# A decoder layer on one core: a twentieth home in two pieces, the dense side steps placed by a table, and an f32 ending

## The chip, the core and the metric

One core of a Trainium2 chip runs the whole layer. The metric is device time in microseconds, the median of the runs. TensorE (PE) multiplies matrices, VectorE (DVE), ScalarE (ACT) and GpSimd (POOL) work on tiles, SyncE (SP) issues most DMAs. Each engine walks its own program in order and waits on semaphores for the others.

## The reference

The layer takes x of 256 tokens by 1024, and a memory of 256 rows:

```python
h = rmsnorm(x, g_mix[l])
proj = h @ w_in[l]          # da_q, da_k, da_v, hg_q, hg_f, hg_i, hg_g, ca_q, gates
y_a = diff_attention(...)   # 4 heads, ALiBi, two softmaxes subtracted with lam
y_b = hgrn2(...)            # gated linear recurrence in chunks, 4 heads
y_c = cross_attention(...)  # keys and values from rmsnorm(mem) @ w_mem_kv
merged = (gt[:, :, 0] * (y_a @ w_branch[l, 0])
          + gt[:, :, 1] * (y_b @ w_branch[l, 1])
          + gt[:, :, 2] * (y_c @ w_branch[l, 2]))
x = x + merged @ w_out[l]
x = x + grouped_moe(rmsnorm(x, g_ffn[l]), ...)   # 16 experts, 2 per token, from one of 4 groups
return rmsnorm(x, g_final)
```

All inputs and outputs are f32. Each expert has three matrices of 1024 by 512.

## The kernel before, in words

**The dense stage.** The projections are 24 JOBS of up to four parts (one part is one chunk of weights, 128 x 1024). A chunk arrives in f32 in a ring of slots. ScalarE rounds it to w_hi (`split_chunk`, L677), and VectorE (odd chunks) or POOL (even chunks, in two halves) subtracts to get w_lo (`split_rest`, L459). The activations are split the same way (act_hi, act_lo). TensorE then forms hi·hi + hi·lo + lo·hi in its fast f32r format: 24 matmuls of 256 columns in a part whose result is wanted transposed (L1002 to L1004), 12 of 512 columns in the others (L1010 to L1012). Job 0, hg_f, runs its parts in order of the chunks' arrival (`rows`, L989).

`schedule()` writes one list, ORDER, that all engines walk. After each part stands the split of the chunk four parts ahead, and then side steps: the small work of the three mixers. `side_work(n - 1)` lists those of a job, and `schedule` spreads the list over the parts of the next job:

```python
beside = side_work(n - 1) if n else []
share = -(-len(beside) // PARTS[n])
...
order += [("side", *w) for w in beside[q * share:(q + 1) * share]]
```

Side steps on TensorE with their partners on VectorE are: `hg_p(level)`, the nine levels of the recurrence (TensorE waits for hg_ready and multiplies at L1044 or, for level 0, L1046; VectorE masks at L1609, multiplies at L1466 to L1468, signals at L1614 and adds at L1617); `da_s`, `da_t`, `da_o` of each head (scores at L1079; VectorE adds the bias at L1636, ScalarE takes the exponentials, VectorE normalises from L1647; transposes at L1088, values, and VectorE copies o_da out at L1661); `hg_o`, `hg_n`, `hg_y` (output, norm, gated result; hg_n begins at L1552 and L1553); `ca_*` for cross attention; `mem_t`, `mem_root`, `mem_row` for the memory's rows and roots.

**The start.** TensorE runs ten warm-up matmuls (L921) and transposes x through PSUM (L928). SP issues the load of rows_mix, then x, then the first unit's four chunks (L499) with three small rows loads between. ScalarE turns the transposed x into act_hi (L687) and then the first chunk into w_hi. VectorE's `mean_root` of x (a bit trick and three Newton steps, L1400 to L1408) stands behind job 0's splits.

**The expert stage.** Tokens are gathered into 64 slots per expert, experts run as 8 PAIRS. The weights are 96 HALVES of 1 MB each, loaded in order of use into 19 HOMES (places in SBUF that the dense stage has left); half j frees its home for half j + 19. The 19th home (SPARE) is made of two pieces. TensorE works in f32: `enter` (gate and up, L1287) and `leave` (down, L1300), each matmul on 64 columns for one expert, the two experts of a pair in turn, 512 columns wide. ScalarE copies a_t (L876) and scales the result to down_hi (L868), VectorE makes down_lo (L1810), TensorE scatters hi and lo back to the tokens (L1320, L1321), and VectorE adds to x (`add_scatter`, L1803).

**The end.** `finish` squares x on ScalarE (L893), sums, takes the root by three Newton steps on VectorE (v_x at L1868, L1400 to L1408), scales (L1872, ScalarE L899), and stores.

## Time and profile before

| | |
|---|---|
| median of 3 runs | 522.2 us (521.93 to 522.88) |
| the profiled execution's own time | 523.74 us |
| its span, first to last instruction | 522.0 us |
| mean granted TensorE clock | 0.987 |
| busy: PE, DVE, ACT, POOL | 499.0, 259.5, 199.0, 125.7 us |
| bytes moved by DMA | 149.27 MB |

The span runs from the first to the last instruction of the core; the device time holds a little more. Busy times are sums over the whole span, and stages differ: the dense stage lasts to about 293 us, where the filler and gather matmuls begin, and the expert stage takes the rest. The granted clock is the share of full speed that TensorE was given.

### The profile page before, as it was taken

The page shows a single profiled execution, that of the slowest core. Times are in us where ns is not written, and L with a number is a line of the kernel's source. Part 1 is how long each engine was busy: PE and PEld are TensorE (multiplying, and loading weights), DVE is VectorE, ACT ScalarE, POOL GpSimd, SP SyncE. Part 2 cuts the span into 40 slices and gives each one's busy share as a digit, 9 for nine tenths or more (in the row PEclk, how much of TensorE's full clock was granted, in tenths as well). Part 3 has the DMA queues.
Part 4 walks back from the last instruction along what each step waited for, and adds up shares of the span by engine and source line. Part 5 has one row for each costly group of instructions (what it writes and reads, how often), then busy time and mean ns, then how long its engine had stood idle before and what let it go on. Part 6 is the DMA issues. An engine that isn't in the chain of part 4 may idle for free.

```text
span 522.0 us, 7350 instructions
## 1 busy us (share of the span) xinstructions
PE 499.0 (96%) x2898; PEld 339.3 (65%) x2898; DVE 259.5 (50%) x471; ACT 199.0 (38%) x318; POOL 125.7 (24%) x119
## 2 busy tenths in 40 slices
PE   7999999998999899999999999999999999999991
PEld 6988799878988788888888863363336333634340
DVE  2877775588456966853673551221222122213135
ACT  5657533433443667755444630131013101310013
POOL 7645353332333444333444000000000000000000
PEclk9999999998999999999999999999999999999996
DMA  8998444444044444448669978999999999999962
GB/s 309 369 343 295 162 162 162 164 160 162 1 162 163 161 162 160 162 161 293 264 235 395 393 268 363 418 422 420 419 420 422 419 419 420 422 420 420 419 259 85
DMA packets 38448, 149.27 MB, mean 286 GB/s; under 512 B 3692, under 2 KB 4104, under 8 KB 27016
## 3 DMA queue, kind: packets, MB, share of 16 engines
q1 hardware_dynamic: 38408, 148.74, 72.9%
q8 instruction: 25, 0.41, 0.3%
q14 instruction: 15, 0.12, 0.1%
HBM read 147.68 MB, written 1.05 MB: 285 GB/s over the span
## 4 chain that ended last, share of the span: by engine, by line
PE 86%; DVE 8%; ACT 2%; issue 2%; POOL 1%; ACTq 0%; DVEq 0%; POOLq 0%
PE bank L1287 21%; PE bank L1300 11%; PE bank L1010 9%; PE bank L1012 9%; PE bank L1011 9%; PE bank L1266 3%; PE bank L1002 3%; PE bank L1003 3%; PE bank L1004 3%; PE bank L989 2%; PE bank L1320 1%; DVE w_lo L459 1%; PE bank L1044 1%; PE bank L1161 1%; PE bank L1321 1%
## 5 line engine op out<-in xcount | busy, mean ns | idle before, releaser
L459 POOL TENSOR_TENSOR w_lo<-slot,w_hi 128x512 fp32r<-128x512 f32 x84 | 114.4, 1383 | 156.2 <-ACT w_hi L677 156.2
L677 ACT ACTIVATE w_hi<-slot 128x1024 fp32r<-128x1024 f32 x84 | 88.4, 1058 | 92.6 <-PE bank L1012 62.5
L1287 PE MATMUL bank<-slot,picked 128*64 128x512 f32 x432 | 111.7, 593 | 1.0 <-issue 1.0
L1287 PEld LDWEIGHTS bank<-slot,picked 128*64 128x64 f32 x432 | 36.2, 137 | 64.2 <-issue 63.9
L459 DVE TENSOR_TENSOR w_lo<-slot,w_hi 128x1024 fp32r<-128x1024 f32 x42 | 58.5, 1395 | 30.6 <-ACT w_hi L677 29.5
L1010 PE MATMUL bank<-w_hi,act_hi 128*128 128x512 f32 x176 | 71.6, 407 | 0.9 <-DVE w_lo L459 0.9
L1012 PE MATMUL bank<-w_hi,act_lo 128*128 128x512 f32 x176 | 68.8, 391 | 0.0
L1011 PE MATMUL bank<-w_lo,act_hi 128*128 128x512 f32 x176 | 68.6, 390 | 0.0
L1300 PE MATMUL bank<-slot,a_t 128*64 128x512 f32 x216 | 56.9, 595 | 0.5 <-ACT a_t L876 0.5
L1810 DVE SCALAR_TENSOR_TENSOR down_lo<-bank,small,down_hi 128x512 fp32r<-128x512 f32 x16 | 12.0, 751 | 61.6 <-ACT down_hi L868 61.6
L1010 PEld LDWEIGHTS bank<-w_hi,act_hi 128*128 128x128 f32 x176 | 33.1, 188 | 7.6 <-issue 1.4
L1012 PEld LDWEIGHTS bank<-w_hi,act_lo 128*128 128x128 f32 x176 | 33.0, 188 | 7.2
L1011 PEld LDWEIGHTS bank<-w_lo,act_hi 128*128 128x128 f32 x176 | 33.2, 188 | 6.2
L1002 PE MATMUL bank<-act_hi,w_hi 128*128 128x256 f32 x128 | 36.9, 288 | 0.1
L1003 PE MATMUL bank<-act_lo,w_hi 128*128 128x256 f32 x128 | 36.2, 283 | 0.0
L1004 PE MATMUL bank<-act_hi,w_lo 128*128 128x256 f32 x128 | 36.2, 283 | 0.0
L1300 PEld LDWEIGHTS bank<-slot,a_t 128*64 128x64 f32 x216 | 17.3, 137 | 26.1 <-issue 25.1
L868 ACT ACTIVATE down_hi<-bank,small 128x512 fp32r<-128x512 f32 x16 | 11.0, 688 | 51.5 <-PE bank L1300 51.5
L876 ACT ACTIVATE a_t<-bank 128x512 f32<-128x512 f32 x8 | 4.8, 598 | 63.6 <-PE bank L1345 63.6
L1825 DVE TENSOR_TENSOR sig<-bank,sig 128x512 f32<-128x512 f32 x8 | 5.5, 692 | 44.4 <-ACT sig L874 44.4
L1828 DVE TENSOR_TENSOR sig<-bank,sig 128x512 f32<-128x512 f32 x8 | 5.5, 692 | 43.1 <-PE bank L1287 43.1
L1002 PEld LDWEIGHTS bank<-act_hi,w_hi 128*128 128x128 f32 x128 | 24.5, 191 | 0.9 <-issue 0.7
(285 smaller groups left out, 838.3 us busy)
## 6 DMA issues: line engine op xcount, KB each, us to landing
slot<-in_w_exp_up_dram SPq DMA_DIRECT2D x28, 1024.0 KB, 19.2
slot<-in_w_in_dram SPq DMA_DIRECT2D x13, 2048.0 KB, 9.1
slot<-in_w_exp_down_dram SPq DMA_DIRECT2D x26, 1024.0 KB, 19.8
slot<-in_w_exp_gate_dram SPq DMA_DIRECT2D x25, 1024.0 KB, 17.4
slot<-in_w_branch_dram SPq DMA_DIRECT2D x3, 2048.0 KB, 7.5
slot<-in_w_mem_kv_dram SPq DMA_DIRECT2D x2, 2048.0 KB, 7.9
slot<-in_w_out_dram SPq DMA_DIRECT2D x2, 2048.0 KB, 7.9
slot_half<-in_w_exp_down_dram SPq DMA_DIRECT2D x4, 1024.0 KB, 23.3
```

The lines of the kernel that those rows point to most:

```text
L459: last = eng.tensor_tensor(lo[:, rows, :], src[:, rows, :], hi[:, rows, :], ALU.subtract)
L677: act.activation(w_hi[g % 4][:, :].rearrange(as_, n=width), src, ACT.Copy).then_inc(hi_ready, 1)
L1002: pe.matmul(dst, hi[:, k, :], x_hi[:, k, :], start=(k == 0), stop=False)
L1003: pe.matmul(dst, hi[:, k, :], x_lo[:, k, :], start=False, stop=False)
L1004: last = pe.matmul(dst, lo[:, k, :], x_hi[:, k, :], start=False, stop=(k == KT - 1))
L1010: pe.matmul(b[t][:, :], t_hi, hi[:, i, :], start=(k == 0), stop=False)
L1011: pe.matmul(b[t][:, :], t_hi, lo[:, i, :], start=False, stop=False)
L1012: last = pe.matmul(b[t][:, :], t_lo, hi[:, i, :], start=False, stop=(k == kn - 1))
L1266: last = pe.matmul(dst, part[:, t, k * P:(k + 1) * P], hot_s[:, t, :], start=(t == 0 and part is xn_hi), stop=(t == TT - 1 and part is xn_lo))
L1287: last = pe.matmul(b[e * SLOTS:(e + 1) * SLOTS, :], picked[:, k, s0 + e * SLOTS:s0 + (e + 1) * SLOTS], ws[e][j], start=(k == 0), stop=(k = ...
L1300: last = pe.matmul(bank[2 + c][e * SLOTS:(e + 1) * SLOTS, :], a_t[:, k, e * SLOTS:(e + 1) * SLOTS], ws[e][j][:, c * 512:(c + 1) * 512], st ...
L1810: dve.scalar_tensor_tensor(down_lo[:, cols], bank[2 + c][:, :], w_slot[p % 2], down_hi[:, cols].bitcast(F32), ALU.mult, ALU.subtract)\
```

## The change

1. **Start.** WARM goes from 10 to 6 warm-up matmuls; three (AGAIN) stand behind the transposes of x. rows_mix and the three rows loads are issued by ScalarE's queue, x first by SP. VectorE casts chunk 0 to w_hi. In job 0, lo·hi of chunk q - 1 runs behind hi·hi and hi·lo of chunk q. For chunks 4 to 7 VectorE and POOL change roles (`by_dve`).
2. **Side steps.** `side_work` is replaced by the table BESIDE, which gives for (job, part) the steps behind it. From job 13 on the steps stand where they stood. Moved are hg_p(0) to hg_p(8) from 3.2, 4.0, 5.1, 6.0, 7.0, 7.1, 8.0, 8.1, 9.0 to 3.3, 4.1, 4.3, 5.2, 6.1, 6.3, 7.1, 8.0, 8.2; da_s(0) to da_s(3) from 7.2, 8.2, 9.2, 10.2 to 7.0, 8.1, 9.1, 10.1; da_t from 8.3, 9.3, 10.3, 11.2 to 8.1, 9.1, 10.1, 11.1 (ahead of the next da_s); da_o from 9.1, 10.1, 11.1, 12.1 to 8.3, 9.3, 10.2, 11.3; hg_n(0) from 11.0 to 10.3 and the others with it; mem_root from 3.1 to 5.1, mem_row from 5.0 to 6.0; x's root goes into job 0 (0.2).
3. **A twentieth home.** `once`, two pieces at 136 and 180 KiB of each partition, holds half 0 only; the other 95 halves go round the 19 homes. It is loaded tenth, behind merged_ready 4. One half (20) instead of two (19, 20) is loaded in quarters.
4. **f32 ending.** In the last pair, the last 512 columns of down (c = 1) are made in two pieces of 256 columns in two banks; ScalarE scales one and VectorE the other into `late`; the scatter is one f32 matmul per token tile instead of hi and lo.
5. **Final root.** ScalarE's Sqrt (its table loaded at the head of `finish`), VectorE's reciprocal and one Newton step take the place of the bit trick and three steps.

```diff
-WARM = 10
+WARM = 6
+AGAIN = 3
...
+BESIDE = {
+    (0, 1): [("gains", 0)], (0, 2): [("x_root", 0)],
...
+    (6, 0): [("mem_row", 0)], (6, 1): hg(4), (6, 3): hg(5),
+    (7, 0): [("da_s", 0)], (7, 1): hg(6),
...
-            order += [("side", *w) for w in beside[q * share:(q + 1) * share]]
+            for what, k in BESIDE.get((n, q), []):
+                order.append(("read", 0, 0) if what == "read_f" else ("side", what, k))
...
+        once = [at_("once0", 136, SLOT // 4), at_("once1", 180, SLOT // 4)]
...
+        def by_dve(g):
+
+            return g % 2 if g // 4 != 1 else 1 - g % 2
...
-            sp.dma_start(rows_mix[0:KT, :], g_mix.rearrange("l (k p) -> (l k) p", p=P)).then_inc(mix_loaded, 16)
...
+                order = list(range(HALVES))
+                if isinstance(r, int):
+
+                    order = order[1:SPARE + 1] + [0] + order[SPARE + 1:]
+                for k in order:
+                    if k == 0:
+
+                        sp.wait_ge(*((merged_ready, 4) if isinstance(r, int) else (scat_read, r * (4 * PAIRS))))
...
+            for _ in range(AGAIN):
+                pe.matmul(bank[0][:, 0:P], ident[:, :], ident[:, :], start=True, stop=True)
...
+                    if q > 0:
+                        rows_lo(q - 1).then_inc(chunk_used, 1)
...
+                        pieces = [(bank[2 + c], c * 512, 512)]
+                        if p == PAIRS - 1 and c == 1:
+
+                            pieces = [(bank[3], 512, 256), (bank[0], 768, 256)]
...
+                    if apart:
+
+                        pe.wait_ge(down_hi_ready, i * 2 + 2)
+                        pe.matmul(dst, token.bitcast(F32), late[:, :], start=True, stop=True)\
+                            .then_inc(scat_done, 1)
+                        continue
...
+            dve.tensor_copy(w_hi[0][:, :].rearrange(as_, n=width), src).then_inc(first_hi_ready, 1)
...
+                    dve.tensor_scalar(late[:, 256:512], bank[0][:, 0:256], w_slot[p % 2], None,
+                                      ALU.mult).then_inc(down_read, 1)
...
-                root_of_tokens(v_x, y_x, n_x, root_ready)
+                dve.scalar_tensor_tensor(v_x, ss_half[:, 2:4], 1.0 / D, ss_x, ALU.mult, ALU.add)\
+                    .then_inc(mean_ready, 1)
...
+                then(dve.reciprocal(y_x, n_x))
```

On TensorE, at the first part of job 0 (w_hi_62 and w_lo_66 belong to chunk 0, w_hi_63 to chunk 1), before:

```order
L989 MATMUL bank<-act_hi,w_hi_62 128x256 [waits turned_read,hi_ready]
L989 MATMUL bank<-act_hi,w_hi_62 128x256 x7
L989 MATMUL bank<-act_lo,w_hi_62 128x256 [waits rest_read]
L989 MATMUL bank<-act_lo,w_hi_62 128x256 x7
L989 MATMUL bank<-act_hi,w_lo_66 128x256 [waits lo_ready_pool]
L989 MATMUL bank<-act_hi,w_lo_66 128x256 x7
L989 MATMUL bank<-act_hi,w_hi_63 128x256 [waits turned_read,hi_ready]
L989 MATMUL bank<-act_hi,w_hi_63 128x256 x7
```

and now:

```order
L947 MATMUL bank<-ident 128x128 x3
L1007 MATMUL bank<-act_hi,w_hi_62 128x256 [waits turned_read,first_hi_ready]
L1007 MATMUL bank<-act_hi,w_hi_62 128x256 x7
L1007 MATMUL bank<-act_lo,w_hi_62 128x256 [waits rest_read]
L1007 MATMUL bank<-act_lo,w_hi_62 128x256 x7
L1007 MATMUL bank<-act_hi,w_hi_63 128x256 [waits turned_read,hi_ready]
L1007 MATMUL bank<-act_hi,w_hi_63 128x256 x7
L1007 MATMUL bank<-act_lo,w_hi_63 128x256 [waits rest_read]
L1007 MATMUL bank<-act_lo,w_hi_63 128x256 x7
L1007 MATMUL bank<-act_hi,w_lo_66 128x256 [waits lo_ready_pool]
L1007 MATMUL bank<-act_hi,w_lo_66 128x256 x7
```

The lo·hi matmuls of chunk 0 (w_lo_66) moved behind the hi parts of chunk 1, and the first matmul waits for first_hi_ready, VectorE's cast, in place of ScalarE's hi_ready.

On VectorE, in job 11, where the output of the third head of differential attention (o_da) is copied out and hg_n starts (tmp is its square, the reduce its sum), before:

```order
L459 TENSOR_TENSOR w_lo_69<-slot_52,w_hi_65 128x1024 [waits hi_ready]
L1621 COPY o_hg<-bank 128x512 [waits hgo_done]
L1552 TENSOR_TENSOR tmp<-o_hg 128x1024 [waits hgo_read]
L1553 TENSOR_REDUCE small<-tmp 128x8 [waits dve_step]
L459 TENSOR_TENSOR w_lo_67<-slot_49,w_hi_63 128x1024 [waits hi_ready,dve_step]
L1661 COPY o_da<-bank 128x2x128 [waits dao_done]
L1418 TENSOR_SCALAR small<-small 128x8
```

and now:

```order
L1700 SCALAR_TENSOR_TENSOR p_da<-p_da,small 128x128 [waits dve_step]
L1700 SCALAR_TENSOR_TENSOR p_da<-p_da,small 128x256
L1705 COPY o_da<-bank 128x2x128 [waits dao_done]
L459 TENSOR_TENSOR w_lo_69<-slot_52,w_hi_65 128x1024 [waits hi_ready]
L1587 TENSOR_TENSOR tmp<-o_hg 128x1024 [waits hgo_read]
L1588 TENSOR_REDUCE small<-tmp 128x8 [waits dve_step]
L1454 TENSOR_SCALAR small<-small 128x8 [waits dve_step]
```

The copy of o_da, behind which the transposes of da_t(3) wait on TensorE, moved ahead of the w_lo and the two passes of hg_n.

On TensorE, in the last leave (slot_55, slot_56 and slot_half_57 hold halves of down for the two experts), before:

```order
L1274 REGISTER_ALU [waits home18_loaded]
L1300 MATMUL bank<-slot_half_57,a_t 64x512 [waits home0_loaded]
L1300 MATMUL bank<-slot_54,a_t 64x512
L1300 MATMUL bank<-slot_half_57,a_t 64x512
L1300 MATMUL bank<-slot_54,a_t 64x512
```

and now, where the columns from 512 on are two pieces of 256:

```order
L1330 MATMUL bank<-slot_56,a_t 64x512 [waits home18_loaded,home17_loaded]
L1330 MATMUL bank<-slot_half_57,a_t 64x512
L1330 MATMUL bank<-slot_56,a_t 64x512
L1330 MATMUL bank<-slot_half_57,a_t 64x512
L1330 MATMUL bank<-slot_56,a_t 64x256 x2
L1330 MATMUL bank<-slot_half_57,a_t 64x256 x2
L1330 MATMUL bank<-slot_56,a_t 64x256 x2
L1330 MATMUL bank<-slot_half_57,a_t 64x256 x2
```

Before, the two experts take turns at every matmul; now each of the second four places holds two matmuls of one expert.

## Rows read from the trace of the kernel before

**Rows 1.** Windows: us; PE, PEld, DVE, ACT, POOL busy; granted clock, DMA share, GB/s.

```profile
104.00:182.00 78.00, 73.75 (x543) 64.24 (x540) 56.11 (x107) 34.98 (x65) 27.93 (x20) 0.98 0.38 135
117.00:130.00 13.00, 11.29 (x126) 10.82 (x126) 11.12 (x18) 5.27 (x11) 3.05 (x2) 0.87 0.46 161
316.00:494.00 178.00, 176.61 (x864) 72.39 (x860) 44.36 (x77) 28.67 (x53) 0.00 (x0) 1.00 1.01 421
```

**Rows 2.** TensorE's waits: waiter <- releaser: us in all, times, longest.

```profile
PE bank L1044 <- DVEq L1614: 2.7, 2, 1.7
...
PE bank L1088 <- DVE o_da L1661: 1.5, 1, 1.5
...
PE bank L1287 <- issue: 1.0, 1, 1.0
...
PE bank L1046 <- DVE mem_lo L1438: 1.0, 1, 1.0
...
PE bank L1010 <- DVE w_lo L459: 0.9, 1, 0.9
```

**Rows 3.** Timeline of the start: start us, us, engine, line, what [idle before].

```profile
0.80 0.41 SPq L480 DMA_DIRECT2D rows_mix<-in_g_mix_dram  x1
...
1.26 0.83 SPq L482 DMA_DIRECT2D x<-in_x_dram  x2
...
1.57 4.64 PE L921 MATMUL bank<-ident 128*128 128x128 f32 x20 [1.57 <-POOL ident L605]
...
7.93 0.84 ACT L687 ACTIVATE act_hi<-bank,small 128x256 fp32r<-128x256 f32 x2 [1.31 <-PE bank L928]
...
9.77 1.22 PE L989 MATMUL bank<-act_hi,w_hi 128*128 128x256 f32 x8 [1.28 <-ACT w_hi L677]
...
12.45 1.21 PE L989 MATMUL bank<-act_hi,w_lo 128*128 128x256 f32 x8 [0.52 <-POOL w_lo L459]
```

**Rows 4.** Source line L499, the four loads of the first unit.

```profile
DMA to landing us min/median/max: 5.2/5.8/7.2
```

**Rows 5.** Tile x in the first 10 us, its two loads.

```profile
DMA to landing us min/median/max: 3.4/3.9/4.3
```

**Rows 6.** Timeline of VectorE, 104 to 125 us.

```profile
104.45 0.69 DVE L1609 TENSOR_TENSOR pm<-bank,masks 128x512 f32<-128x512 f32 x1 [1.43 <-PE bank L1044]
...
105.86 1.79 DVE L1467 TENSOR_TENSOR qp_t<-qp_t,tot 128x512 f32<-128x512 f32 x1
...
108.29 0.69 DVE L1617 TENSOR_TENSOR at<-at,pm 128x512 f32<-128x512 f32 x1
...
113.46 1.02 DVE L1636 SCALAR_TENSOR_TENSOR p_da<-distance,bank 128x384 f32<-128x384 f32 x2 [0.46 <-PE bank L1079]
...
118.20 0.18 DVE L1647 RECIPROCAL small<-small 128x4 f32<-128x4 f32 x1 [1.93 <-ACT p_da L796]
...
124.93 0.69 DVE L1617 TENSOR_TENSOR at<-at,pm 128x512 f32<-128x512 f32 x1
```

**Rows 7.** Timeline of VectorE, the tail.

```profile
508.69 0.75 DVE L1810 SCALAR_TENSOR_TENSOR down_lo<-bank,small,down_hi 128x512 fp32r<-128x512 f32 x1 [0.90 <-ACT down_hi L868]
...
509.36 2.47 DVE L1803 TENSOR_TENSOR x<-x,bank 128x512 f32<-128x512 f32 x4
...
513.35 0.15 DVE L1868 SCALAR_TENSOR_TENSOR small<-small 128x2 f32<-128x2 f32 x1
...
515.56 1.41 DVE L1872 SCALAR_TENSOR_TENSOR final<-x,small,slot 128x512 f32<-128x512 f32 x2
```

**Rows 8.** Chain that ended last: start us, us, what, xcount.

```profile
16.71 5.94 PE bank L989 x48
...
295.45 4.51 PE bank L1161 x20
...
500.66 7.22 PE bank L1300 x32
```

**Rows 9.** Timeline of VectorE at 175 us.

```profile
175.05 0.42 DVE L1661 COPY o_da<-bank 128x256 f32<-128x256 f32 x1
```

More of the change, by code:

```diff
@@ new lines, in hg @@
+def hg(*levels):
+    return [("hg_p", level) for level in levels]
+BESIDE = {
+    (0, 1): [("gains", 0)], (0, 2): [("x_root", 0)],
+    (1, 0): [("lam_in", 0)], (1, 1): [("root", 0), ("lam", 0)], (1, 2): [("read_f", 0)],
+    (2, 0): [("mem_t", 0)], (2, 1): [("mem_t", 1)],
+    (3, 0): [("mem_squares", 0), ("mem_t", 2)], (3, 1): [("mem_t", 3)], (3, 3): hg(0),
+    (4, 1): hg(1), (4, 3): hg(2),
+    (5, 1): [("mem_root", 0)], (5, 2): hg(3),
+    (6, 0): [("mem_row", 0)], (6, 1): hg(4), (6, 3): hg(5),
+    (7, 0): [("da_s", 0)], (7, 1): hg(6),
+    (8, 0): hg(7), (8, 1): [("da_t", 0), ("da_s", 1)], (8, 2): hg(8), (8, 3): [("da_o", 0)],
+    (9, 0): [("hg_o", 0)], (9, 1): [("da_t", 1), ("da_s", 2)], (9, 2): [("hg_o", 1)], (9, 3): [("da_o", 1)],
+    (10, 1): [("da_t", 2), ("da_s", 3)], (10, 2): [("da_o", 2)], (10, 3): [("hg_n", 0)],
+    (11, 0): [("hg_n", 1)], (11, 1): [("da_t", 3)], (11, 2): [("hg_n", 2), ("hg_n", 3)], (11, 3): [("da_o", 3)],
+    (12, 0): [("hg_y", 0)], (12, 1): [("hg_y", 1)], (12, 2): [("ca_s", 0)],
+    (13, 0): [("ca_t", 0)], (13, 1): [("ca_s", 1)], (13, 2): [("da_n", 0)], (13, 3): [("da_n", 1)],
+    (14, 0): [("ca_o", 0), ("ca_t", 1)], (14, 1): [("ca_s", 2), ("da_n", 2)], (14, 2): [("da_n", 3)],
+    (15, 0): [("ca_o", 1), ("ca_t", 2)], (15, 1): [("ca_s", 3)],
+    (16, 0): [("ca_o", 2)], (16, 1): [("ca_t", 3)],
+    (17, 0): [("ca_o", 3)], (17, 1): [("da_y", 0)], (17, 2): [("da_y", 1)],
+    (21, 0): [("turn_merge", 0)], (22, 0): [("turn_merge", 1)],
+}
@@ L185, in schedule @@
     for n in range(NJ):
-        beside = side_work(n - 1) if n else []
-        share = -(-len(beside) // PARTS[n])
         early = JOBS[n][0] in BRANCH or JOBS[n][0].startswith("w_out")
@@ L430, in chunk_no, with lo_count, wait_lo, wait_hi @@
             return sum(PARTS[:n]) + q
+        def by_dve(g):
+            return g % 2 if g // 4 != 1 else 1 - g % 2
+        def lo_count(g):
+            return sum(by_dve(c) == by_dve(g) for c in range(g + 1))
+        def wait_lo(eng, g):
+            eng.wait_ge(lo_ready[by_dve(g)], lo_count(g))
+        def wait_hi(eng, g):
+            eng.wait_ge(*((hi_ready, g) if g > 0 else (first_hi_ready, 1)))
         def chunk_used_by(g):
@@ L500, in load_first @@
                     .then_inc(first_loaded[q], 16)
-            load_first(0)
-            for i, (g, n) in enumerate(((g_mem, KT), (g_ffn, KT), (lower, HEADS))):
-                sp.dma_start(rows[KT * i:KT * i + n, :], g.rearrange("l (k p) -> (l k) p", p=P))\
-                    .then_inc(rows_loaded, 16)
-            for q in range(1, 4):
+            for q in range(4):
                 load_first(q)
@@ L628, in _ @@
             for what, n, q in ORDER:
-                if what == "split" and chunk_no(n, q) % 2 == 0:
+                if what == "split" and not by_dve(chunk_no(n, q)):
                     split_rest(pool, n, q)
@@ L649, in _ @@
         def _(act):
+            act.dma_start(rows_mix[0:KT, :], g_mix.rearrange("l (k p) -> (l k) p", p=P)).then_inc(mix_loaded, 16)
+            for i, (g, n) in enumerate(((g_mem, KT), (g_ffn, KT), (lower, HEADS))):
+                act.dma_start(rows[KT * i:KT * i + n, :], g.rearrange("l (k p) -> (l k) p", p=P))\
+                    .then_inc(rows_loaded, 16)
             act.wait_ge(warm_ready, 1)
@@ L888, in finish @@
             def finish(before):
+                act.activation(warm, warm, ACT.Sqrt)
                 for n in range(4):
@@ L1571, in side @@
             def side(kind, k):
-                if kind == "lam":
+                if kind == "x_root":
+                    dve.wait_ge(squares_done, 2)
+                    mean_root(ss_x, r_x, r_ready)
+                elif kind == "root":
+                    dve.wait_ge(job_done, 1)
+                    dve.wait_ge(r_row_ready, 1)
+                    for h in range(HEADS):
+                        last = dve.tensor_tensor(f_t[:, h, :], first_out[h], r_row[:, :], ALU.mult)
+                    last.then_inc(row_scaled, 1)
+                elif kind == "lam":
                     dve.wait_ge(lam_exp, 2)
@@ L1692, in _ @@
             for what, n, k in ORDER:
-                if what == "split" and chunk_no(n, k) % 2 == 1:
+                if what == "split" and by_dve(chunk_no(n, k)):
                     split_rest(dve, n, k)
```

184 lines of the change are left out of this document (84 added, 100 removed).

## The prediction

> **What bounds the kernel now.** The profiled execution took 523.74 us with a span of 522.0, so 1.74 us lie around the span; the median of the runs shown is 522.2. The sum below is made as a difference on the profiled execution and set against the median, which puts the profiled run's own time at 1.5 us above it both before and after. I read three views first. In the busy times by stretch [rows 1] TensorE works 176.61 of 178 us in the expert stage while the DMA share is 1.01, and 73.75 of 78 us in the busiest part of the dense stage, where VectorE has 56.11. So TensorE sets the time, with the DMAs close behind it in the expert stage, and a change can win little more than TensorE's idle time, the time it spends at its lower clock, and the two ends of the program. The list of TensorE's waits [rows 2] gives the dense idle time by cause: 2.7 + 1.5 + 1.0 + 0.9 = 6.1 us, all on VectorE; the 1.0 us "issue" row lies in the expert stage at 493 us. The timelines of the start [rows 3] and of the tail [rows 7] show the ends.
>
> A wait costs a little more than its idle time: eight matmuls that run between waits take 1.21 us [rows 3], eight out of an unbroken run of 48 take 5.94/6 = 0.99 [rows 8], so each restart loses 0.2.
>
> **The start.** Before, the 20 warm-up passes last to 1.57 + 4.64 = 6.21, act_hi follows 1.72 later (7.93) and is done 0.84 later, at 8.77; the first real matmul waits until 9.77, since ScalarE makes w_hi of chunk 0 behind act_hi [rows 3]. After, 12 passes end at 1.57 + 12 x 0.232 = 4.35. x is SP's first issue, at 0.80 instead of 1.26 [rows 3], and its two tiles land 3.4 to 4.3 us behind their issues [rows 5], at 4.2 to 5.5. With the same 1.72 behind the landing act_hi could start between 6.4 and 7.2; I take 7.0, as the transposes of tile 0 still share the time in which tile 1 lands. VectorE makes w_hi meanwhile: the chunk is issued right behind x (at 2.1 before, at 1.65 after) and lands at least 5.2 later [rows 4], near 6.85 if the first of the four is the quickest. No row shows this cast; the nearest VectorE rows, of half its size, take 0.69 [rows 6], so it needs between 0.69 and 1.38 and ends at 7.55 to 8.25, beside act_hi (7.85). First matmul at 7.95, so **-1.8**. The slow end is a landing 0.9 later than taken, -0.9; the fast end the quickest cast, -2.1. The wait of 0.52 for POOL's w_lo at 12.45 [rows 3] goes, since lo·hi of a chunk now runs a part later: -0.52 and its restart -0.2. Start: **-2.5** (-1.6 to -2.8).
>
> The root of x on VectorE now runs inside job 0 instead of ahead of the loop, beside POOL's splits; its ten small steps are short alone. TensorE asks for the turned root two parts of 24 matmuls behind the end of job 0 (48 x 0.124 = 6.0 [rows 8]), so I take 0.2 of stall (0 to 1.6, if some of the steps wait for POOL as the slow row in [rows 6] does).
>
> **The table of side steps.** Four rows of TensorE's waits on VectorE go, five waits in all.
> - hg_p (2.7 in two waits [rows 2]): the first follows one part behind its predecessor, though VectorE needs from 104.45 to 108.98 for it (4.5 us) [rows 6]; in the table two parts lie between, 5.4 to 6 us (one part is 24 matmuls of 0.124 [rows 8], or 12 of twice the columns, a little less). The second was held behind da_s(0), whose softmax and the queue behind it run from 113.46 to 124.93 [rows 6]; now four parts and the hg_p between them lie between da_s(0)'s scores and this hg_p, some 12.3 us by my count of their matmuls, for the 11.5 and the handing over: a slack of about 0.6.
> - da_t(3) (1.5): the copy of o_da at 175.05 [rows 9] stood behind a w_lo and the first two passes of hg_n; it now stands ahead of them. What becomes later is hg_n, which nobody asks for until hg_y, four parts on; there I see a slack of about 0.3 and take 0.1 of stall.
> - L1046 (1.0): hg_p(0) was one part too soon behind VectorE's mem_lo; it goes a part later and a part is 2.7. The w_lo at L1010 (0.9) stood behind job 0's READ, in which VectorE waits for ScalarE; that READ moves behind the w_lo.
> Together -6.1, and -0.2 for each of five restarts: **-7.1**. Against it the stalls above and one at hg_p(7): **+0.4** (0.2 + 0.1 + 0.1; 0 to 2.0).
>
> **The clock.** In 117 to 130 us the granted clock was 0.87 on average [rows 1]. It has two levels, 2.4 and 1.2 GHz, so 13 x 0.13 / 0.5 = 3.4 us were at 1.2, right behind the two hg_p waits, and half of their work, 1.65 us, was lost. With the waits gone TensorE has no gap over 0.6 there: **-1.65** (0 if one wait stays).
>
> **The twentieth home.** Load k (from 20) is still freed by half k-19, as j freed j+19 before; 20 whole halves and a quarter of the next lie ready either way. From 316 to 494 the DMA share is 1.01 at 421 GB/s [rows 1], so what comes later is set by transfers that start with the first freed home, and this start moves with TensorE. **0** (down to -1.1, rival A). Its cover: if the pieces at 136 and 180 KiB were late, the first expert half would wait, but they are asked for after merged_ready 4, tens of us ahead.
>
> **The f32 ending.** Before, ScalarE and VectorE scale the last 512 columns one behind the other, and VectorE's down_lo at 508.69 (0.75) keeps the four adds waiting until 509.36; they run 0.6 apart to 511.83 [rows 7]. After, the two halves are scaled side by side, and VectorE is free for the adds about 0.35 earlier: **-0.33**. TensorE's two single f32 scatters cost 0.45 each (20 passes of 256 columns in 4.51 us [rows 8], so 0.226 per 256) and stay behind the adds' 0.6. The root: from v_x at 513.35 to the last scaling at 515.56 are 2.21 us [rows 7], a bit trick and three steps of about 0.55. One ScalarE Sqrt with two hand-overs (0.4), a reciprocal (0.2) and one step (0.55) with v_x make 1.28: **-0.93**. The table for Sqrt loads while ScalarE waits for the adds; without that cover it would cost 1.3.
> What no row shows is the last leave cut to 256 columns. 32 passes of 64-column pairs of 512 take 7.22 us, 0.226 each [rows 8], although a lone f32 pass of 512 columns costs 0.45: the two experts of a pair run beside each other. In the new order each expert has two pieces in a row. If pairs still overlap, nothing is lost; if none does, four groups lose 0.43 each, 1.7. I take **+0.43**: one neighbour in the row e0,e0,e1,e1 is still of the other expert.
>
> **The sum.** -2.5 - 7.1 - 1.65 + 0.4 + 0 - 0.33 - 0.93 + 0.43 = -11.65. Predicted: 522.2 - 11.65 = **510.6** (the profiled run's own scale: 512.1).
>
> **The rivals.**
> A. The home removes the 1.0 us wait near 493 and its restart, as one more half is ready at the first expert: 509.5. For it: the wait has no other cause than a load. Against: the share of 1.01 in all of the stretch ahead of it.
> B. The clock rises later at the start. Twelve passes and 16 transposes go ahead of the first matmul, where there were 20 and 16; before, the first eight real matmuls took 1.22 us, as those at 12.45 [rows 3], so the clock was up. If the 16 matmuls of part 0 now go at 1.2 GHz they lose 16 x 0.124 = 2.0: 512.6. By the Trainium skill ("TensorE: Matmul & The Clock Gate", section "Part 4: PE-mode transpose") transposes do not count as busy for the clock in the way that matmuls do, which would make this case likelier than the three matmuls behind the transposes suggest; no row here tells the two kinds apart.
> C. The table does not do what it says at one place: VectorE is late at hg_p(7) or hg_y, where the slack is 0.6 and 0.3. One wait of 1.7 with its restart and the low clock behind it returns, 1.7 + 0.2 + 1.65 = 3.55: 514.1.
> D. The other side: VectorE becomes the bound of 104 to 182 us. It has 56.11 busy [rows 1] and stands idle for ScalarE's exponentials four times 1.93 [rows 6], 64 us in all; the shorter stretch would be 78 - 6.3 = 71.7 (6.3: its two hg_p waits, da_t, three restarts and the clock, less 0.15 of stall). The same form, 128x512 f32 of two tensors, takes 0.69 or 1.79 [rows 6], the latter beside a POOL split. If all 21 of the recurrence's multiplications paid the 1.1 more, VectorE would need 64 + 23 = 87 and the kernel 522.2 - 5.35 + 9 = 526 (5.35 is the rest of the gain). It decides from 83.4 us on, that is 18 of the 21. Against it: in the rows only some do, and POOL is busy 27.93 of 78. The Trainium skill ("SBUF — State Buffer", section "SBUF: two separate sides") has it that VectorE and GpSimd take a shared port pair in turn, the loser standing still for the other's whole instruction; the rows 0.69 and 1.79 agree, and by it a denser placing of VectorE's steps would meet POOL more often.
>
> **How the numbers follow.** Chances: the forecast 0.48, A 0.12, B 0.18, C 0.15, D or a sum of several costs that ends at or above the time before 0.07. A measurement of this kernel tells about 0.2%, 1.0 us, from no change. The forecast's own range is 509.7 to 511.9, from the fast and the slow end of the start (-0.3, +0.9) and of the leave (-0.43, +1.27), not all at once. Adding A below and B and C above gives 508.8 to 514.2; D stays outside. Faster by over 0.2%: 0.93, within 0.2%: 0.03, slower: 0.04.
>
> **What would show it.** First real matmul near 8.0 and the end of job 0 near 20; none of the four VectorE rows among TensorE's waits; granted clock 1.00 from 117 to 130; the wait near the end of the expert stage of about 1.0 still there with a DMA share near 1.01; last-pair passes of the leave that no longer start in pairs; v_x to the last scaling in 1.3. I would be wrong if VectorE's busy time in the dense stage grows by contention, or if the leave's pieces lose the whole 1.7.

## The result

The changed kernel takes 518.28 us (median of 4 runs, 517.69 to 518.54), the kernel before beside it 522.07 (521.66 to 522.88). The ratio is 0.9919 with a 95% interval of 0.9905 to 0.9934: it is faster by 4 us, where 11.6 were predicted, and lies outside the predicted range of 508.8 to 514.2. Its profiled execution took 518.54 us, with a span of 516.7.

TensorE's waits in the changed kernel (us in all, times, longest) answer to [rows 2]:

```profile
PE bank L953 <- DVEq L1445: 3.0, 1, 3.0
...
PE bank L1312 <- issue: 1.2, 1, 1.2
PE bank L1091 <- DVE o_hg L1599: 1.0, 1, 1.0
PE bank L1007 <- DVE w_hi L1487: 0.8, 1, 0.8
PE bank L1312 <- DMA slot<-in_w_exp_up_dram: 0.5, 1, 0.5
```

The four rows on hg_p, da_t, mem_lo and the w_lo are gone, as predicted. In their place stand one wait of 3.0 on L953, where TensorE turns x's root, one of 1.0 on L1091, where it turns hg_y's result, and a second short one on an expert's load. Busy times by stretch, as in [rows 1]:

```profile
30.00:40.00 10.00, 10.00 (x63) 9.46 (x63) 5.74 (x19) 6.32 (x8) 2.54 (x2) 0.84 1.01 331
104.00:182.00 78.00, 76.96 (x534) 66.90 (x533) 61.75 (x112) 38.78 (x69) 30.25 (x22) 1.00 0.42 143
117.00:130.00 13.00, 13.00 (x132) 12.30 (x131) 11.37 (x17) 5.76 (x13) 4.28 (x3) 1.00 0.47 163
```

The stretch of 104 to 182 us is now full: 76.96 busy instead of 73.75, the clock at 1.00 where it was 0.87 from 117 to 130. But from 30 to 40 us, right behind the 3.0 us wait, the clock is 0.84: 10 x 0.16 / 0.5 = 3.2 us at 1.2 GHz, 1.6 us lost.

The same kernel's timeline of the start answers to [rows 3]:

```profile
6.66 1.57 ACT L693 ACTIVATE act_hi<-bank,small 128x256 fp32r<-128x256 f32 x4 [1.73 <-PE bank L943]
...
7.94 0.69 DVE L1487 CAST w_hi<-slot 128x1024 fp32r<-128x1024 f32 x1 [7.01 <-DMA slot<-in_w_in_dram]
...
8.69 1.22 PE L1007 MATMUL bank<-act_hi,w_hi 128*128 128x256 f32 x8 [0.81 <-DVE w_hi L1487]
```

and VectorE's timeline shows the root of x behind the split of chunk 6 (the first line), for which it had stood idle 1.41 us until ScalarE's w_hi came:

```profile
21.05 2.08 DVE L459 TENSOR_TENSOR w_lo<-slot,w_hi 128x1024 fp32r<-128x1024 f32 x1 [1.41 <-ACT w_hi L683]
23.06 1.26 DVE L1449 TENSOR_SCALAR small<-small 128x2 f32<-128x2 f32 x1
24.35 1.23 DVE L1436 TENSOR_SCALAR small<-small 128x2 int32<-128x2 int32 x1
25.49 0.15 DVE L1438 TENSOR_SCALAR small<-small 128x2 f32<-128x2 f32 x1
...
27.33 1.31 DVE L1441 SCALAR_TENSOR_TENSOR small<-small 128x1 f32<-128x1 f32 x2
...
29.25 0.16 DVE L1444 SCALAR_TENSOR_TENSOR small<-small 128x2 f32<-128x2 f32 x1
```

POOL's splits in the same stretch:

```profile
19.41 6.14 POOL L459 TENSOR_TENSOR w_lo<-slot,w_hi 128x512 fp32r<-128x512 f32 x4 [3.11 <-ACT w_hi L683]
26.00 2.49 POOL L459 TENSOR_TENSOR w_lo<-slot,w_hi 128x512 fp32r<-128x512 f32 x2 [0.45 <-ACT w_hi L683]
```

The root begins at 23.06 and ends at 29.41, while TensorE had waited for it since about 26.5. Its steps take 1.2 to 1.3 us while POOL splits, and 0.15 to 0.18 in POOL's gap from 25.55 to 26.00 and behind 28.49. Where the two kernels stand when the same matmul starts (from the timelines of TensorE, first matmul of each) says where the time went:

| first matmul of | before | after | difference |
|---|---|---|---|
| job 1 | 22.48 | 20.66 | -1.82 |
| job 1, part 2 (behind the turned root) | 28.82 | 29.77 | +0.95 |
| job 2 (behind the low clock) | 34.58 | 37.11 | +2.53 |
| job 13 (all moved steps behind it) | 192.05 | 187.53 | -4.52 |
| the last job | 279.62 | 275.11 | -4.51 |
| the last leave | 500.59 | 496.54 | -4.05 |
| (VectorE) the last scaling | 515.56 | 510.33 | -5.23 |

So 1.8 us were won at the start and 4.4 lost on the root; the moved steps won 7.1, the expert stage lost 0.5, the tail won 1.2. These sums are those of the two profiled executions. The medians differ by less, 3.8, since the profiled execution of before was 1.5 us above the median of its runs.

The tail answers to [rows 7]. VectorE in the changed kernel:

```profile
503.97 0.48 DVE L1857 TENSOR_SCALAR late<-bank,small 128x256 f32<-128x256 f32 x1
...
506.85 0.69 DVE L1847 TENSOR_TENSOR x<-x,bank 128x512 f32<-128x512 f32 x1 [0.17 <-PE bank L1353]
...
509.06 0.15 DVE L1919 SCALAR_TENSOR_TENSOR small<-small 128x2 f32<-128x2 f32 x1
...
510.33 1.41 DVE L1934 SCALAR_TENSOR_TENSOR final<-x,small,slot 128x512 f32<-128x512 f32 x2
```

From v_x to the last scaling are 1.27 us (2.21 before), from the first scatter of the last pair at 503.93 to the last add 3.61 (3.94 before, from 507.89).

### The profile page after: what moved, and what is told of

The parts are those of the page before. It is cut to its first block, busy times and chain, and to the rows that moved or that the text cites. A ratio compares the mean times of both kernels' runs of the same rounds, so it can differ in the third digit from the quotient of the medians.

```text
span 516.7 us, 7376 instructions
## 1 busy us (share of the span) xinstructions
PE 498.2 (96%) x2912; PEld 340.6 (66%) x2912; DVE 259.8 (50%) x466; ACT 200.6 (39%) x320; POOL 124.4 (24%) x119
## 4 chain that ended last, share of the span: by engine, by line
PE 84%; DMA 7%; DVE 6%; issue 1%; ACT 1%; SPq 0%; DVEq 0%; ACTq 0%
PE bank L1312 18%; PE bank L1330 10%; PE bank L1035 10%; PE bank L1037 9%; PE bank L1036 9%; DMA slot<-in_w_exp_up_dram 5%; PE bank L1027 4%; PE bank L1028 3%; PE bank L1029 3%; PE bank L1291 3%; PE bank L1007 2%; PE bank L1356 1%; PE bank L1069 1%; DMA slot<-in_w_in_dram 1%; PE bank L1186 1%; PE bank L1357 1%
## 5 line engine op out<-in xcount | busy, mean ns | idle before, releaser
L459 POOL TENSOR_TENSOR w_lo<-slot,w_hi 128x512 fp32r<-128x512 f32 x84 | 113.0, 1366 | 153.1 <-ACT w_hi L683 152.2
L459 DVE TENSOR_TENSOR w_lo<-slot,w_hi 128x1024 fp32r<-128x1024 f32 x42 | 56.0, 1332 | 38.3 <-ACT w_hi L683 37.6
L1330 PE MATMUL bank<-slot,a_t 128*64 128x512 f32 (+1 forms) x228 | 56.9, 573 | 0.5 <-ACT a_t L888 0.5
L1861 DVE SCALAR_TENSOR_TENSOR down_lo<-bank,small,down_hi 128x512 fp32r<-128x512 f32 x15 | 11.3, 751 | 60.7 <-ACT down_hi L880 60.7
L1330 PEld LDWEIGHTS bank<-slot,a_t 128*64 128x64 f32 x228 | 18.7, 137 | 31.3 <-issue 29.8
L880 ACT ACTIVATE down_hi<-bank,small 128x512 fp32r<-128x512 f32 x15 | 10.3, 688 | 50.6 <-PE bank L1330 50.6
L1027 PEld LDWEIGHTS bank<-act_hi,w_hi 128*128 128x128 f32 x128 | 25.3, 197 | 0.5 <-issue 0.3
```

The lines of the kernel that those rows point to most:

```text
L459: last = eng.tensor_tensor(lo[:, rows, :], src[:, rows, :], hi[:, rows, :], ALU.subtract)
L1027: pe.matmul(dst, hi[:, k, :], x_hi[:, k, :], start=(k == 0), stop=False)
L1330: last = pe.matmul(b[e * SLOTS:(e + 1) * SLOTS, 0:width], a_t[:, k, e * SLOTS:(e + 1) * SLOTS], ws[e][j][:, at_col:at_col + width], start= ...
L1861: dve.scalar_tensor_tensor(down_lo[:, cols], bank[2 + c][:, :], w_slot[p % 2], down_hi[:, cols].bitcast(F32), ALU.mult, ALU.subtract)\
```

## The experiments

Each kernel was timed in turn with the kernel before on one chip, so ratios are compared, not times of different chips. In the diffs a minus line is the changed kernel's, unless another is named.

**root_before_loop.** x's root where it stood before, and the splits beside it dealt so that VectorE has none while it runs.

```diff
-    (0, 1): [("gains", 0)], (0, 2): [("x_root", 0)],
+    (0, 1): [("gains", 0)],
...
-            return g % 2 if g // 4 != 1 else 1 - g % 2
+            return g % 2 if g // 4 != 1 else int(g >= 6)
...
                     split_rest(dve, 0, b)
+            dve.wait_ge(squares_done, 2)
+            mean_root(ss_x, r_x, r_ready)
```

> The changed kernel with x's root back ahead of the loop on VectorE (behind job 0's own splits), and chunks 4 and 5 split by POOL, 6 and 7 by VectorE. Theory L (the changed kernel lost 4.9 us because x_root starts late behind the splits of chunks 4 and 6 and its steps then wait for POOL; 3.2 of wait at L953 and 1.6 of low clock behind it): the root is ready near 24, the wait of 3.0 goes, the granted clock of 30 to 40 us is 1.00, and the time falls by 4 to 5 us, to about 513.7. Rival M (VectorE has too much work there wherever the root stands): the wait comes back as one on a w_lo of chunks 6 or 7, of 1.5 us or more, and the time is 516 to 518.

Measured: 514.19 us, ratio 0.9826 (0.9803 to 0.9848) against the changed kernel's 0.9919: 0.0093 of 522, 4.9 us. Its window of 30 to 40 us, and three of the root's steps on VectorE:

```profile
30.00:40.00 10.00, 10.00 (x62) 8.80 (x61) 8.56 (x20) 5.60 (x8) 2.55 (x2) 1.00 0.99 324
```

```profile
17.36 0.15 DVE L1451 TENSOR_SCALAR small<-small 128x2 f32<-128x2 f32 x1
...
21.09 2.46 DVE L1443 SCALAR_TENSOR_TENSOR small<-small 128x1 f32<-128x1 f32 x2
23.58 0.16 DVE L1446 SCALAR_TENSOR_TENSOR small<-small 128x2 f32<-128x2 f32 x1
```

The root runs from 17.36 to 23.74, the clock stays at 1.00, and only 0.3 us of wait, on POOL's w_lo of chunk 4, is left there. Theory L holds: the late root cost the changed kernel more than the 3.8 us that it gained in all.

**roles_as_before.** The splits of chunks 4 to 7 dealt as before; the root stays in its new place.

```diff
-            return g % 2 if g // 4 != 1 else 1 - g % 2
+            return g % 2
```

> The changed kernel with the splits of chunks 4 to 7 dealt as in the kernel before (POOL 4 and 6, VectorE 5 and 7); x_root stays behind part 0.2, but no longer behind chunk 6 on VectorE. Theory L: x_root starts 1.5 to 2 us earlier, near 21.3, the wait at L953 falls from 3.0 to about 1.2, and the time to about 515.5. Rival M: the wait stays over 2.5 us since the steps are slow anyway, time 517 to 518.5; a wait of up to 0.5 on chunk 4's w_lo from POOL can come on top.

Measured: 514.91 us, ratio 0.9841 (0.9818 to 0.9863). VectorE's first and last step of the root, and what is left of the wait:

```profile
21.39 1.23 DVE L1449 TENSOR_SCALAR small<-small 128x2 f32<-128x2 f32 x1
...
26.43 0.16 DVE L1444 SCALAR_TENSOR_TENSOR small<-small 128x2 f32<-128x2 f32 x1
```

```profile
PE bank L1027 <- POOL w_lo L459: 1.3, 1, 1.3
```

The start came where L put it, 1.7 us earlier. The steps took 5.2 us, not 6.3, and the wait at L953 is gone; a wait of 1.3 on POOL's chunk 4 came in its place, more than the 0.5 that was allowed for. With the first run this says that the place in VectorE's queue decides: behind chunk 6's split the root is too late, ahead of it it is not. It does not part the late start from the slow steps, since this edit moves POOL's splits too (its four halves end at 25.08 and the next begin at 27.07, behind the root, where the changed kernel's next begin at 26.00, beside it).

**pool_quarters.** POOL's splits of chunks 4 to 7 in four instructions each, to see what a slow step waits for.

```diff
-            step = src.shape[1] // (1 if by_dve(g) else 2)
+            step = src.shape[1] // (1 if by_dve(g) else 4 if g // 4 == 1 else 2)
```

> The changed kernel with POOL's splits of chunks 4 to 7 in four instructions each instead of two. If a small VectorE step stands still for the rest of the POOL instruction that it meets (theory L), the slow steps of x_root shrink from about 1.25 us to 0.65 or less, the root is ready 2 to 3 us earlier, the wait at L953 falls below 1 us, and the time is about 514.5. Rival (the two share bandwidth, or the steps are slow by themselves): the steps together last as long as before, 6.3 us, and the time stays at 518.

Measured: 518.18 us, ratio 0.9901 (0.9876 to 0.9927), the same as the changed kernel. VectorE beside the shorter POOL instructions:

```profile
23.03 0.70 DVE L1449 TENSOR_SCALAR small<-small 128x2 f32<-128x2 f32 x1
23.76 0.66 DVE L1436 TENSOR_SCALAR small<-small 128x2 int32<-128x2 int32 x1
...
25.85 0.67 DVE L1444 SCALAR_TENSOR_TENSOR small<-small 128x2 f32<-128x2 f32 x1
26.56 2.42 DVE L1441 SCALAR_TENSOR_TENSOR small<-small 128x1 f32<-128x1 f32 x2
...
29.59 0.16 DVE L1444 SCALAR_TENSOR_TENSOR small<-small 128x2 f32<-128x2 f32 x1
```

Half of the expectation came true. A slow step is now 0.66 to 0.70 where it was 1.23, so a step waits for one POOL instruction; but more steps are slow (the pair at 26.56 takes 2.42), and together they last from 23.03 to 29.75, 6.7 us. The root gets through about one slow step per POOL instruction and finishes soon after POOL's splits do: 0.2 to 1.5 us behind them in the timelines of `before`, `after`, this run, `roles_as_before`, `root_before_loop`, `best` and `root_behind_chunk4`. The Trainium skill ("SBUF — State Buffer", section "SBUF: two separate sides") says that VectorE and GpSimd share a port pair as an exclusive lock: of a GpSimd instruction and a VectorE instruction that runs in a 2-port mode (or has two SBUF inputs, beside a GpSimd one that reads SBUF), whichever starts first holds the pair for its whole instruction. The durations 0.66 and 1.23 agree with it; in which mode these steps run, no row shows. Shorter POOL instructions do not help, as more of them come between.

**hg_y_later.** hg_y one part later.

```diff
-    (12, 0): [("hg_y", 0)], (12, 1): [("hg_y", 1)], (12, 2): [("ca_s", 0)],
+    (12, 1): [("hg_y", 0)], (12, 2): [("hg_y", 1), ("ca_s", 0)],
```

> The changed kernel with hg_y(0) behind part 12.1 and hg_y(1) behind part 12.2, one part later each. If the 1.0 us wait at L1091 is VectorE's hg_n one part late, it goes and nothing else moves: 1.0 to 1.2 us less, about 517.2. Rival: the waiting moves to the next reader of hg_n's result, or hg_y's later work delays the splits behind it, and the time stays at 518.3.

Measured: 516.48 us (515.09 to 517.31), ratio 0.9875 (0.9853 to 0.9896). The wait at L1091 is gone. The gain is 2.3 us instead of 1.1, and the rows at the start say why that figure is not hg_y's alone:

```profile
30.00:40.00 10.00, 10.00 (x71) 9.27 (x70) 7.21 (x21) 6.32 (x8) 2.54 (x2) 1.00 0.98 318
```

```profile
PE bank L953 <- DVEq L1445: 3.0, 1, 3.0
```

The wait for the root is the same 3.0 us, and yet in this execution the clock did not fall behind it. In `pool_quarters`, with the same 3.0 us wait, it did: 0.83 from 30 to 40 us. So the 1.6 us of low clock are in two of the three profiled executions with this wait, and a median can hold them in part.

**best.** Both repairs, root_before_loop and hg_y_later, in one kernel.

(Its diff is the two above.)

> Both repairs in one kernel: x's root ahead of the loop with chunks 4 and 5 on POOL and 6 and 7 on VectorE, and hg_y one part later. Alone the first gave a ratio to the kernel before of 0.983 and the second took away the 1.0 us wait at L1091. If the two losses are independent, the ratio is 0.980 to 0.981, some 10 us faster than the kernel before and 1 us faster than the first repair alone. Rival: without the wait the next late partner of VectorE takes its place, and the ratio stays at 0.983.

Measured: 513.06 us, ratio 0.9815 (0.9793 to 0.9838). The wait at L1091 is gone here too. The ratio lies between the theory's 0.980 to 0.981 and the rival's 0.983, and its interval holds both: the second repair's 1 us is seen in the waits and is not clear in the times.

**best_rows_between.** `best` with the three small rows loads back on SP between the loads of chunk 0 and chunk 1.

```diff
-            for q in range(4):
-                load_first(q)
+            load_first(0)
+            for i, (g, n) in enumerate(((g_mem, KT), (g_ffn, KT), (lower, HEADS))):
+                sp.dma_start(rows[KT * i:KT * i + n, :], g.rearrange("l (k p) -> (l k) p", p=P))\
+                    .then_inc(rows_loaded, 16)
+            for q in range(1, 4):
+                load_first(q)
```

> The kernel with both repairs, with the three small rows loads back on SP between chunk 0 and chunk 1, as in the kernel before. Theory S (the first real matmul came at 8.7 instead of the predicted 7.95 because chunk 0 now shares the DMA engines from the start with chunks 1 to 3, issued right behind it): chunk 0 lands 0.4 to 0.8 us earlier, the first matmul comes near 8.1 and the time falls by 0.5. Rival: x's two tiles ahead of it set the landing, the first matmul stays at 8.5 to 8.9 and the time does not change.

Measured: 512.29 us (512.02 to 512.75) beside 513.06 (512.75 to 513.31) for `best` on the same chip, ratio 0.9801 (0.9778 to 0.9823). VectorE's cast and TensorE's first matmul in `best`, then with the rows between:

```profile
7.71 0.73 DVE L1489 CAST w_hi<-slot 128x1024 fp32r<-128x1024 f32 x1 [6.78 <-DMA slot<-in_w_in_dram]
...
8.50 1.22 PE L1009 MATMUL bank<-act_hi,w_hi 128*128 128x256 f32 x8 [0.78 <-DVE w_hi L1489]
```

```profile
7.31 0.69 DVE L1490 CAST w_hi<-slot 128x1024 fp32r<-128x1024 f32 x1 [6.38 <-DMA slot<-in_w_in_dram]
...
8.06 1.21 PE L1010 MATMUL bank<-act_hi,w_hi 128*128 128x256 f32 x8 [0.22 <-DVE w_hi L1490]
```

Chunk 0 lands 0.4 us earlier and the first matmul starts 0.44 earlier. One pair would not carry this, as the cast begins anywhere from 7.70 to 8.60 in the eight profiles with the start of the changed kernel. But the shortest of the four landings is 6.0 to 6.9 us behind its issue in these eight, and 5.2 to 5.9 in the six profiles with the rows loads between chunks 0 and 1 (three of them have the start of the kernel before). That is what theory S says: issued back to back, the later chunks take time from the first. Not parted from it is that the three rows loads also leave ScalarE's queue.

**best_home19.** `best` with the 19 homes of before (the ring counted from half 0, no `once`, halves 19 and 20 in quarters).

```diff
-QUARTERED = (HOMES + 1,)
+QUARTERED = (HOMES, HOMES + 1)
...
-            return k > 0 and (k - 1) % HOMES != SPARE
+            return k % HOMES != SPARE
...
-            s, e = HOME_AT[(k - 1) % HOMES]
+            s, e = HOME_AT[k % HOMES]
```

> The kernel with both repairs, with the 19 homes, their order of loading and the two quartered halves of the kernel before. By the prediction the twentieth home gives nothing: the same time within 0.5 us, the waits on a load near the end of the expert stage together 1.0 to 1.9 us in both. Rival A (it saves a wait): 1.0 us or more slower than with the home. Rival N (it costs): 0.5 us or more faster.

Measured: 512.45 us (511.75 to 515.26), ratio 0.9815 (0.9789 to 0.9841), the same as `best`. Near the end of the expert stage its waits have one short row, as in the kernel before, and those of `best` (the second fence) have two:

```profile
PE bank L1304 <- issue: 1.2, 1, 1.2
```

```profile
PE bank L1314 <- issue: 1.2, 1, 1.2
PE bank L1314 <- DMA slot<-in_w_exp_up_dram: 0.8, 1, 0.8
```

**both_home19.** The rows between and the 19 homes together (the two diffs above, on `best`).

> The kernel with both repairs and with the rows loads between chunk 0 and chunk 1, with the 19 homes of the kernel before. Alone each of these two gave 0.7 and about 0.6 us (the latter not clear of noise). If the second wait on a load near 480 us belongs to the twentieth home's order of loading, it is absent here too (0 instead of 1.0 us), the first matmul comes at 8.1, and the time is 0.5 to 1.0 us below the kernel with both repairs and the rows between, a ratio to the kernel before near 0.979. Rival: the two waits merge into one of the same sum, and the time is the same.

Measured: 512.34 us, ratio 0.9793 (0.9767 to 0.9818). The second wait is here again, 0.5 us on a load of up, without the twentieth home. So it can come without the home. Yet all nine profiles with the home have it (0.4 to 1.0 us), and only this one of the five without: both rows together are 1.6 to 2.0 us with the home and 1.0 to 1.5 without. The home, with the other quartering that comes with it, seems to cost about half a us of waiting there, which the times of `best` and `best_home19` do not show as a difference; why it does stays open. Rival A falls: the home removes no wait.

**best_old_ending.** `best` with the last 512 columns in one piece again, scaled to hi and lo and scattered in f32r; the new root stays.

```diff
-                        if p == PAIRS - 1 and c == 1:
+                        if False:
```

(and the same for the three other places of the f32 ending.)

> The kernel with both repairs, with the last pair's second 512 columns again in one piece, scaled by ScalarE into hi and by VectorE into lo, and scattered as two f32r matmuls; the new root stays. By the traces the f32 ending gave 0.35 us between the leave and the last add and cost 0.1 in the leave: 0.2 to 0.4 us slower than with it, which 5 rounds can hardly tell from nothing; the stretch from the first scatter of the last pair to the last add is 3.9 us instead of 3.6. Rival (the split leave hides a larger loss): it is faster by 0.5 us or more.

Measured: 512.90 us, ratio 0.9811 (0.9787 to 0.9834), not to be told from `best`. VectorE's last low part and the four adds:

```profile
499.30 0.75 DVE L1865 SCALAR_TENSOR_TENSOR down_lo<-bank,small,down_hi 128x512 fp32r<-128x512 f32 x1 [0.90 <-ACT down_hi L882]
499.97 2.47 DVE L1851 TENSOR_TENSOR x<-x,bank 128x512 f32<-128x512 f32 x4
```

As before, the adds run 2.47 us behind a down_lo, and from the first scatter to the last add are 3.93 us (3.60 in `best`). The 0.3 us of the f32 ending are in the rows and below what the times can tell.

**table_only.** The kernel before with the table from job 2 on. The expectation says that it has hg_y's later places; in fact it had those of the changed kernel, so the 1.0 us wait belongs in it.

```diff
-        beside = side_work(n - 1) if n else []
-        share = -(-len(beside) // PARTS[n])
...
-            order += [("side", *w) for w in beside[q * share:(q + 1) * share]]
+            order += [("side", *w) for w in BESIDE.get((n, q), [])]
```

> The kernel before with the table of side steps alone, from job 2 on, with hg_y in the later places of the second repair; start, homes, ending and root are those of the kernel before. By the alignment of the two traces the table took 7.05 us off the dense stage of the changed kernel, 1.65 of it the low clock of 117 to 130 us, and lost 1.0 at hg_y. Theory: 5.5 us faster than the kernel before where that low clock is not in every execution of it, up to 8 where it is; the waits on L1044, L1088 and L1046 are gone, the one on the w_lo at L1010 (0.9) stays, since job 0's READ does not move. Rival: without the swap of roles at the start the table meets later splits, and gives under 4.

Measured: 517.68 us, ratio 0.9894 (0.9871 to 0.9917), 5.5 us faster than before, as the theory had it. Its waits:

```profile
PE bank L1038 <- DVE o_hg L1536: 1.0, 1, 1.0
PE bank L982 <- DVE w_lo L431: 0.9, 1, 0.9
```

The hg_p, da_t and mem_lo waits are gone, hg_y's 1.0 and the w_lo's 0.9 are there. The table alone is no slower than the whole change.

**before_again.** The kernel before, unchanged, profiled a second time.

> The kernel before, unchanged, profiled once more. Theory P (the 3.4 us of low clock between 117 and 130 us in the first profile fell in that execution and not in most: its own time was 1.5 us above the median): the waits on L1044 are the same 2.7 us, the granted clock of 117 to 130 us is near 1.00 and the own time is 521.5 to 522.5. Rival: the clock falls there in every execution, and the own time is above the median for another reason.

Measured: ratio 0.9992 (0.9974 to 1.001), own time of the profiled execution 522.97 us.

```profile
117.00:130.00 13.00, 11.30 (x139) 10.69 (x138) 10.77 (x19) 5.97 (x13) 3.05 (x2) 1.00 0.47 164
```

```profile
PE bank L1044 <- DVEq L1614: 2.7, 2, 1.7
PE bank L1010 <- DVE w_lo L459: 1.6, 1, 1.6
```

The waits on L1044 are the same 2.7 us, but the clock of 117 to 130 us is 1.00 where it was 0.87 [rows 1]. Theory P holds in the clock. The own time lies above the 521.5 to 522.5 it named, and one row shows 0.7 of it: the w_lo at L1010 is waited for 1.6 us here and 0.9 in [rows 2].

**root_behind_chunk4.** The changed kernel with hg_y later and the rows between, the root directly behind chunk 4's split, VectorE splitting 4 and 7, POOL 5 and 6.

```diff
-    (0, 1): [("gains", 0)], (0, 2): [("x_root", 0)],
+    (0, 0): [("x_root", 0)], (0, 1): [("gains", 0)],
...
-            return g % 2 if g // 4 != 1 else 1 - g % 2
+            return g % 2 if g // 4 != 1 else int(g in (4, 7))
```

> The changed kernel with hg_y later and the rows loads between chunks 0 and 1, x's root directly behind the split of chunk 4, chunks 4 and 7 split by VectorE and 5 and 6 by POOL. Theory: the root takes 6.1 us wherever POOL splits beside it, so only its start counts; it starts near 19.3 and is ready near 25.4, TensorE asks for it near 26.0, and the wait of 0.6 on POOL's w_lo of chunk 4 goes: 0.6 us less than the kernel with the root ahead of the loop and the rows between, a ratio near 0.979. Rival: POOL's splits of chunks 5 and 6 last longer beside the root and hold it until 26.5 or later; a wait of 0.5 to 1.5 us at the turned root comes back and the ratio is 0.980 to 0.983.

Measured: 512.64 us (512.12 to 514.06), ratio 0.9825 (0.9809 to 0.9840).

```profile
19.81 1.27 DVE L1450 TENSOR_SCALAR small<-small 128x2 f32<-128x2 f32 x1
...
26.02 0.16 DVE L1445 SCALAR_TENSOR_TENSOR small<-small 128x2 f32<-128x2 f32 x1
```

The root takes 6.4 us again, 19.81 to 26.18, and TensorE turns it at 26.39 without a listed wait; the wait on chunk 4 is gone. The rival's wait at the turned root did not come, and yet the ratio is in the rival's range of 0.980 to 0.983, and its interval does not hold the theory's 0.979. In this execution chunk 0 was cast at 7.88 and the first matmul started at 8.63, 0.57 later than in best_rows_between, for a reason that has nothing to do with the root. So the 0.6 us are gone from the waits and not shown in the times. The lowest ratios are those of `best_rows_between` and `both_home19`, some 10 us below the kernel before and 6 below the changed one; `best` and its other variants lie within their intervals.

## Why the prediction was wrong

Step by step, predicted and measured (in the traces, unless a ratio is named):

| step | predicted | measured |
|---|---|---|
| start, to job 1 | -2.5 | -1.8 |
| x's root in job 0 | +0.2 | +4.4 (3.0 wait, its restart, 1.6 of low clock); 4.9 in the ratios |
| table, five waits and restarts | -7.1 | five gone; net -7.05 to job 13 with the next two rows in it, so about -6.4 for the table itself |
| stall at hg_y and hg_p(7) | +0.2 | +1.0 at hg_y, none at hg_p(7) |
| low clock of 117 to 130 | -1.65 | in one profiled execution of the kernel before, not in the other |
| twentieth home | 0 | nothing clear in the times; the two waits near the end 1.7 instead of 1.0, the expert stage +0.5 |
| adds, root of the end | -0.33, -0.93 | -0.33, -0.94 |
| split leave | +0.43 | +0.1 |

On the scale of the two profiled executions 5.2 us were won, 6.45 less than the 11.65 of the sum (its terms add up to 11.68). The root accounts for 4.2 of them, the table with hg_y and the clock for 1.5, the start for 0.7 and the expert stage for 0.5, less 0.35 that the tail did better. The medians show 1.4 less still, as the profiled execution of before stood above its median.

**The step that failed** is "its ten small steps are short alone ... so I take 0.2 of stall (0 to 1.6)". Two things were wrong in it. The steps are not short there, as they are not alone (the profile lists twelve instructions, in nine groups). In the kernel before, the same chain ran beside POOL's splits too; its first and last step on VectorE there:

```profile
18.36 0.16 DVE L1413 TENSOR_SCALAR small<-small 128x2 f32<-128x2 f32 x1
...
24.30 0.16 DVE L1408 SCALAR_TENSOR_TENSOR small<-small 128x2 f32<-128x2 f32 x1
```

That is 6.1 us, where the like chain in the tail, with POOL idle, took 2.2 from v_x to the scaling [rows 7]. I costed the stall without these rows. And the new place is behind the split of chunk 6, which the change had just given to VectorE, so the root starts 4.7 us later than before (23.06 against 18.36). In the kernel before it was ready at 24.46 and TensorE turned it at 25.36; TensorE's demand moved to about 26.5, the root's end by more. Start and duration together end it at 29.41, 3.0 behind the demand. root_before_loop and roles_as_before show it from two sides: move the root ahead, or move the split away, and the wait at the root goes. That fast steps alone would have done as well (23.06 + 2.2 = 25.3, ahead of 26.5) is worked out and not run: no run has the root in this place without POOL beside it. My upper bound of 1.6 was half of the real wait, and the range of the forecast, made from the start and the leave, did not even hold that bound. As a mechanism it is rival D's, at a place that D did not name: D looked for it from 104 to 182 us, where VectorE's denser placing did no harm, 76.96 of 78.

**The clock term** was a fact of one execution. I took 1.65 us out of the profiled run and subtracted it from a median that holds it only now and then; the sign was in the text already, as the profiled execution stood 1.5 us above the median. before_again has the same waits on hg_p with the clock at 1.00.

**The start.** The warm-up and the transposes went as predicted (act_hi at 6.66, taken at 7.0), and rival B did not come: the first eight matmuls take 1.22 us as before. The Trainium skill's remark on transposes ("TensorE: Matmul & The Clock Gate", section "Part 4: PE-mode transpose") would have made B likelier; no loss of that kind is in this trace. What was late is chunk 0, on VectorE at 7.94 where I had it landed by 6.85: I took the smallest of four landings as the first's and did not ask what the other three would do when issued right behind it (0.4 us in best_rows_between). This term moves between executions, too: in the eight profiles with this start the first matmul comes at 8.50 to 9.34. The cast itself took 0.69, my lower bound.

**hg_y** was named in rival C with a slack of 0.3, and was 1.0 late. **The table** did what it was said to: table_only gives 5.5 us with hg_y's 1.0 lost and the w_lo's 0.9 still there, 7.4 without them, beside 7.1 predicted, though its interval is over 1 us wide on either side. The traces give less: 7.05, less 1.65 of clock, with the 1.0 of hg_y put back, is 6.4. Part of what is missing is the restart. I read 0.2 from the 1.21 us of eight matmuls, which run to the end of the last one; from their start at 12.45 to the start of the next eight at 13.51 are 1.06, and from there to the next 0.95, so a restart there costs about 0.1. **The tail** came out step by step but for the leave, where two neighbours of one expert cost 0.1 us in all: TensorE ran them beside those of the other expert all the same (below).

## What to carry to other kernels

Before a chain of small steps is moved, read how long the same chain takes in the trace where its new neighbours run, not how long one step takes alone, and list what stands ahead of it on its own engine after the change. A low clock that one profile shows is a property of that execution until a second profile shows it too; set the profiled run's own time against the median before it goes into a sum. Of loads issued back to back the first landed later here, so the one that is waited for should get a head start.
